# Banded attention stage of a transformer block: another order of the work on four engines

### What is the reference?

```python
# x (1, 1024, 1024) f32; 8 stick-breaking heads, 8 sliding-window heads (2 kv heads) of 64; 32 experts, top 4
h = rms_norm(x, attn_norm)
sb_q, sb_k, sb_v, sw_q, sw_k, sw_v = split(h @ w_in + b_in)
sb = stick_breaking_attention(sb_q, sb_k, sb_v)
sw = sliding_window_attention(sw_q, sw_k, sw_v, rel_bias, sinks)   # query blocks of 128, keys of 2 blocks
mixed = concatenate([rms_norm(sb, sb_out_norm), rms_norm(sw, sw_out_norm)], -1)
x = x + mixed @ w_out + b_out
x = x + moe_ffn(rms_norm(x, ffn_norm), ...)     # router, top 4 of 32, softmax, clamped SwiGLU experts
return rms_norm(x, final_norm)
```

### What does the change do?

On TensorE the second half of the transpose of the expert input (`turn_h2(t, 1)`) goes ahead of the step's projection and attention transpose. On ScalarE the copy of the first half goes to the end of step 16, from step 17, and the copies of the output weights go to the end of a step. On VectorE `places` goes behind `mix_low_part`, `sw_sinks` one step earlier, `sw_rows` ahead of the next unit's `band`, and the low parts of the output weights to the end of a step. The output weights are split one block a step, at steps 2 to 7, 9 and 10. On GpSimd `write_records` goes one step later, behind the queries of that step, and the wait for its transfer one step later too; in the last steps it stays where it was.

```diff
@@ constants
-WO_AT = {2: (0, 1), 3: (2, 3), 5: (4, 5), 6: (6, 7)}
+WO_AT = {2: (0,), 3: (1,), 4: (4,), 5: (5,), 6: (6,), 7: (7,), 9: (2,), 10: (3,)}
+WO_ORDER = [k for step in sorted(WO_AT) for k in WO_AT[step]]
@@ -716,9 +717,12 @@
             k_sw_parts(1)
             for step in range(LAST):
                 if step + 2 < STEPS:
-                    if tile_at(step - 1, 20) is not None:
-                        pool.wait_ge(d_record, 16 * TOPK * (tile_at(step - 1, 20) + 1))
+                    if tile_at(step - 2, 20) is not None:
+                        pool.wait_ge(d_record, 16 * TOPK * (tile_at(step - 2, 20) + 1))
                     q_sw_parts(step + 2)
+                t = tile_at(step - 1, 20)
+                if t is not None and step + 2 < STEPS:
+                    write_records(t)
                 t = tile_at(step, 6)
                 if t is not None:
                     for n in range(2 * t, 2 * t + 2):
@@ -733,7 +737,7 @@
                     rstd(x2_var, t + 1, x2_rstd, col(64 + t), col(56 + t))
                     pool.wait_ge(x2_rstd, t + 1)
                 t = tile_at(step, 20)
-                if t is not None and t < NT - 1:
+                if t is not None and t < NT - 1 and step + 3 >= STEPS:
                     write_records(t)
 
             write_records(NT - 1)
@@ -967,7 +971,7 @@
                 for step in steps:
                     k, half = step // 2, step % 2
                     if t == 0 and half == 0:
-                        pe.wait_ge(wo_split, k + 1)
+                        pe.wait_ge(wo_split, WO_ORDER.index(k) + 1)
                     cols = slice(512 * half, 512 * half + 512)
                     m_h, m_l = mix_high[:, t % 2, k, :], mix_low[:, t % 2, k, :]
                     for a, b, first, last in ((m_h, wo_high, k == 0, False), (m_h, wo_low, False, False),
@@ -1007,6 +1011,9 @@
                 pe.transpose(bank[0:NE, 7, 2 * P:3 * P], gates[:, t, :], ident).then_inc(rank_ready, 1)
 
             def before_turn(step):
+                t = tile_at(step, 17)
+                if t is not None:
+                    turn_h2(t, 1)
                 t = tile_at(step, MIX_TURN)
                 if t is not None:
                     turn(("mix", t, 0))
@@ -1020,9 +1027,6 @@
                 t = tile_at(step, 16)
                 if t is not None:
                     turn_h2(t, 0)
-                t = tile_at(step, 17)
-                if t is not None:
-                    turn_h2(t, 1)
                 t = tile_at(step, 17)
                 if t is not None:
                     router(t)
@@ -1407,15 +1411,11 @@
                 if t >= 2:
                     act.wait_ge(op_ready, t - 1)
                 if t == 0:
-                    act.wait_ge(wo_split, KT)
+                    act.wait_ge(wo_split, max(WO_ORDER.index(k) for k in range(4, KT)) + 1)
                 act.copy(mix_high[:, t % 2, 4 * part:4 * part + 4, :], bank[:, 4 + g % 2, :].rearrange("p (k t) -> p k t", k=4)
                          ).then_inc(mix_high_ready, 1)
 
             def out_stage(step):
-                for k in WO_AT.get(step, ()):
-                    if k % 4 == 0:
-                        act.wait_ge(d_wo[k // 4], 16)
-                    act.copy(wo_high[:, k], wo_sb[k // 4][:, k % 4]).then_inc(wo_high_ready, 1)
                 t = tile_at(step, BAND)
                 if t is not None:
                     sink_term(t)
@@ -1434,11 +1434,16 @@
                     x2_square(t)
                 t = tile_at(step, 17)
                 if t is not None:
-                    h2_turned(t, 0)
                     h2_turned(t, 1)
                 t = tile_at(step, 18)
                 if t is not None:
                     soft_gates(t)
+                for k in WO_AT.get(step, ()):
+                    act.wait_ge(d_wo[k // 4], 16)
+                    act.copy(wo_high[:, k], wo_sb[k // 4][:, k % 4]).then_inc(wo_high_ready, 1)
+                t = tile_at(step, 16)
+                if t is not None:
+                    h2_turned(t, 0)
 
             for u in range(SB, NU):
                 weights(u)
@@ -1820,18 +1825,9 @@
             def out_stage(step):
                 if step == 0:
                     keep_out(SB // 2 - 1)
-                for k in WO_AT.get(step, ()):
-                    dve.wait_ge(wo_high_ready, k + 1)
-                    dve.tensor_tensor(wo_low[:, k], wo_sb[k // 4][:, k % 4], wo_high[:, k], ALU.subtract).then_inc(wo_split, 1)
-                t = tile_at(step, 20)
-                if t is not None:
-                    places(t)
-                t = tile_at(step, BAND)
+                t = tile_at(step, BAND - 1)
                 if t is not None:
                     sw_sinks(t)
-                t = tile_at(step, 5)
-                if t is not None:
-                    sw_rows(t)
                 t = tile_at(step, 6)
                 if t is not None:
                     mix_variance(t, 0)
@@ -1844,6 +1840,9 @@
                 if t is not None:
                     mix_low_part(t, 0)
                     mix_low_part(t, 1)
+                t = tile_at(step, 20)
+                if t is not None:
+                    places(t)
                 t = tile_at(step, 13)
                 if t is not None:
                     residual(t)
@@ -1853,6 +1852,9 @@
                 t = tile_at(step, 15)
                 if t is not None:
                     normed(t)
+                for k in WO_AT.get(step, ()):
+                    dve.wait_ge(wo_high_ready, WO_ORDER.index(k) + 1)
+                    dve.tensor_tensor(wo_low[:, k], wo_sb[k // 4][:, k % 4], wo_high[:, k], ALU.subtract).then_inc(wo_split, 1)
                 t = tile_at(step, 18)
                 if t is not None:
                     routing(t)
@@ -1864,10 +1866,14 @@
             for k in range(TOPK):
                 chain(dve.tensor_copy(index_words[:, :, k, :], token_rows))
             for u in range(SB, NU):
+                if tile_at(u - SB, 5) is not None:
+                    sw_rows(tile_at(u - SB, 5))
                 if u + 1 < NU:
                     band(u + 1)
                 out_stage(u - SB)
             for step in range(STEPS, LAST + 1):
+                if tile_at(step, 5) is not None:
+                    sw_rows(tile_at(step, 5))
                 out_stage(step)
```

### What does the profiler show before the change?

How to read it: one execution, slowest core, us unless ns; L and a number is a source line. 1 busy time by engine, 2 the same in 40 slices (tenths; PEclk the granted TensorE clock), 3 DMA queues, 4 the chain that set the end, 5 groups by cost and what they waited for, 6 DMA issues and landing times.

```text
span 2123.2 us, 37943 instructions
## 1 busy us (share of the span) xinstructions
PE 1996.2 (94%) x11351; PEld 1570.6 (74%) x11352; DVE 1571.8 (74%) x1958; ACT 1397.8 (66%) x1880; POOL 463.5 (22%) x625
## 2 busy tenths in 40 slices
PE   6999999888885999999999999999999999999994
PEld 4788888777773788887787777877876778576583
DVE  5566576756677799997896887887886788685596
ACT  4567777754323688887786776876776677585484
POOL 2212213545431111111111111111111112021013
PEclk9999999889996999999999999999999999999996
DMA  6101020211137899999998998998997899796695
GB/s 222 40 21 31 21 60 21 100 40 61 61 111 245 296 379 369 379 375 346 319 370 286 314 337 289 344 353 279 344 336 260 294 336 339 246 346 238 213 345 195
DMA packets 249636, 507.49 MB, mean 239 GB/s; under 512 B 44502, under 2 KB 61708, under 8 KB 249324
## 3 DMA queue, kind: packets, MB, share of 16 engines
q1 hardware_dynamic: 233948, 463.25, 61.5%
q0 software_dynamic: 15632, 43.53, 8.0%
HBM read 472.09 MB, written 38.55 MB: 240 GB/s over the span
## 4 chain that ended last, share of the span: by engine, by line
PE 81%; DVE 6%; SPq 3%; ACT 3%; DMA 3%; issue 3%; POOL 1%; ACTq 0%; POOLq 0%; DVEq 0%
PE bank L1112 31%; PE bank L1134 16%; PE bank L875 9%; PE bank L1146 7%; PE bank L1163 3%; PE bank L956 2%; PE bank L975 2%; PE bank L903 2%; SPq L511 2%; PE bank L1102 1%; PE bank L1080 1%; PE bank L1118 1%; DMA slot_in<-slot_rows 1%; SPq L522 1%; DMA xg<-h_rows,gather_idx 1%
## 5 line engine op out<-in xcount | busy, mean ns | idle before, releaser
L1943 DVE TENSOR_TENSOR w_low<-gu_w,w_high 128x1024 fp32r<-128x1024 f32 x528 | 618.9, 1222 | 224.3 <-ACT w_high L1479 214.3
L1479 ACT CAST w_high<-gu_w 128x1024 fp32r<-128x1024 f32 x528 | 537.8, 1052 | 242.0 <-PE bank L1134 125.5
L1112 PE MATMUL bank<-w_high,x_high 128*128 128x512 f32 x1056 | 416.6, 395 | 2.1 <-DVE w_low L1943 2.1
L1112 PE MATMUL bank<-w_high,x_low 128*128 128x512 f32 x1056 | 414.3, 392 | 0.0
L1112 PE MATMUL bank<-w_low,x_high 128*128 128x512 f32 x1056 | 413.7, 392 | 0.0
L1943 DVE TENSOR_TENSOR w_low<-dn_w,w_high 128x1024 fp32r<-128x1024 f32 x264 | 315.6, 1227 | 24.1 <-ACT w_high L1479 19.3
L1479 ACT CAST w_high<-dn_w 128x1024 fp32r<-128x1024 f32 x264 | 270.2, 1050 | 24.8 <-PE bank L1112 19.5
L1112 PEld LDWEIGHTS bank<-w_high,x_high 128*128 128x128 f32 x1056 | 199.3, 189 | 45.4 <-DVE w_low L1943 2.8
L1112 PEld LDWEIGHTS bank<-w_high,x_low 128*128 128x128 f32 x1056 | 199.1, 189 | 42.7
L1112 PEld LDWEIGHTS bank<-w_low,x_high 128*128 128x128 f32 x1056 | 199.3, 189 | 41.7
L1134 PE MATMUL bank<-w_high,act_high 128*128 128x512 f32 x528 | 216.5, 410 | 0.0
(11 more groups left out here) (244 smaller groups left out, 3182.2 us busy)
## 6 DMA issues: line engine op xcount, KB each, us to landing
gu_w<-in_w_gate_up SPq DMA_DIRECT2D x528, 512.0 KB, 10.6
dn_w<-in_w_down SPq DMA_DIRECT2D x132, 1024.0 KB, 17.2
w_st<-in_w_in SPq DMA_DIRECT2D x14, 512.0 KB, 3.8
xt<-in_x SPq DMA_DIRECT2D x8, 512.0 KB, 9.2
wo_sb<-in_w_out SPq DMA_DIRECT2D x2, 2048.0 KB, 10.5
x<-in_x SPq DMA_DIRECT2D x8, 512.0 KB, 4.3
residual_rows<-x SPq DMA_DIRECT2D x8, 512.0 KB, 2.6
h_rows<-h SPq DMA_DIRECT2D x8, 512.0 KB, 2.8
```

The lines of the kernel that those rows point to most:

```text
L1112: mm = pe.matmul(bank[:, 2 * h + g, :], a[:, k, :], b, start=False, stop=last)
L1479: act.copy(w_high[:, u % RING, :], src).then_inc(high_ready, 1)
L1943: dve.tensor_tensor(w_low[:, u % RING, :], raw, w_high[:, u % RING, :], ALU.subtract).then_inc(split_ready, 1)
```

### How fast was the old version?

| | before |
|---|---|
| time, median of 3 runs | 2126.07 us (2123.31 to 2126.89) |
| profiled execution, its own time | 2125.05 us |
| span of the profiled execution | 2123.2 us |
| PE busy | 1996.2 us (94%) |
| DVE busy | 1571.8 us (74%) |
| ACT busy | 1397.8 us (66%) |
| POOL busy | 463.5 us (22%) |
| chain that ended last | PE 81%, DVE 6%, ACT 3%, issue 3% |

### Did it help?

New time over old: 0.9867, so faster.

The changed kernel takes 2096.6 us (median of four runs, 2090.2 to 2102.0), the kernel before 2124.7 us (four runs, 2122.6 to 2126.9). The ratio is 0.9867, with a 95% interval of 0.9828 to 0.9905: 28 us or 1.3% faster. The changed kernel's four runs lie at two levels, 2090.2 and 2091.5, and 2101.7 and 2102.0; its profiled execution took 2101.7 us, with a span of 2099.9 us, and so shows 23.3 us of the gain.

What follows compares the result with a forecast made beforehand. Between about 410 and 650 us, four engines hand work over and the last sets each step. Gains of 10, 3 and 3 us sum to 16, less 2 gives 14 net: 2112 us, range 2104 to 2121.

Steps and rivals of the forecast that it cites:

- 10 for the placing: Last tiles, VectorE: `places` delays outputs leaving PSUM; moving it returns 3.3 us a tile in three tiles, 10 us.
- 3 for the second transpose: Before the router: moving it ahead of the projection hides ScalarE's copy, 2.7 us over four waits, about 3 with the tail.
- 3 for the output weights: Stage start: copying one block a step, at its end, returns some 3 of TensorE's 8.8 idle us.
- 2 off for the later records: GpSimd: records land a step later, ahead of queries two steps on; with shorter steps and an unmoved serial tail, 2 us off.
- The forecast named the earlier sinks: ScalarE's sink term waits behind `places`; the change gives `sw_sinks` a step earlier, with no separate time.
- GpSimd takes some back: Later records ahead of queries, and shorter steps, return part of the gain; counted with the serial tail at 2 us.
- The forecast's rival, queries held up by records: Later records delay queries; TensorE waits about 5 us in three tiles: about 2133 us; slower by over 0.2% given 0.04.

### Why the gain was twice the forecast

**The main cause** is that TensorE waits less for what the other engines hand over. Over the eight tiles it is idle 13.4 us instead of 29.1, and busy 149.4 us instead of 160.9, at a granted clock of 0.97 instead of 0.89. The end of the stage takes 2.7 us more, and the stage of 267.9 us became 243.4 us. By parts: placing the expert slots (`places`) behind the low part of a tile's outputs, together with the later record writes, gave 12.5 us of the stage when these two moves alone were made in the kernel before. Putting the sink term and the row sums late again in the changed kernel cost 8.0 us, and splitting the output weights as before cost 3.5 us. The three make 24.0 of 24.5 us, if parts add; those that go through the same queues do not, as the placing shows.

The forecast was 14 us: 10 for the placing, 3 for the second transpose, 3 for the output weights, 2 off for the later records, and nothing of its own for the sink term and the row sums.

**The sinks and the row sums: the step that failed most, a term put at nothing.** The forecast named the earlier sinks and gave them no time beside the placing's; the row sums it did not name. Putting both back cost 8.0 us of the stage. Part of it is in the first four tiles, which have no placing: there the forecast gave 3 us in all, and TensorE was 9.4 us earlier at the same scores, of which this part makes 4.9. The trace with both late shows the path: the row product waits for the next unit's `band` and holds TensorE's values, and ScalarE's high part waits for the sink term.

**The records: the wrong sign.** The forecast said that "GpSimd takes some back" and counted 2 us off. In fact the later records are what makes the placing's move pay in full: with records and placing moved the stage was 7.2 us shorter than with the placing alone, and with only the records put back in the changed kernel it was 14.8 us longer. The forecast's rival, queries held up by records, named the right mechanism on the wrong side of the change: it is what happens without the new order. Placing and records together were put at 8 us and gave 12.5.

**`places` on the path: right in place, wrong in what it needs.** The forecast read that the placing stands between a tile's transposed outputs and their low part, and gave 10 us for moving it, in three tiles. Moved alone, it gave 5.3 us of the stage (6.7 us of the time). The placing then ends later, the records that GpSimd writes behind it end later, and GpSimd's queries stand behind those. So TensorE's waits for the low part (13.5 us before, 4.6 then) came back in part as waits for queries (3.0 us before, 9.1 then). The 3.1 us given for the placing are 2.7 us of it and the sink term behind it (504.88 to 507.94 us in the trace before).

**The clock: a term that was missing.** The forecast took a wait as worth its length. In the last four tiles the idle time fell by 10.3 us (13.8 to 3.5 us), and the busy time by 5.1 us more with it, at a granted clock of 1.00 instead of 0.94. The clock there is 1.00 in all four kernels that are idle for at most 6.5 us, and 0.94 to 0.98 in the four that are idle for 10.2 us or more. In the kernel before, a wait of 3.4 us ended at 509.52 us, and the granted clock was 0.50, the lower level, from 511.0 to 514.2 us. The Trainium skill says, on the page "TensorE: Matmul & The Clock Gate", section "What's actually happening", that the clock passes all pulses or half of them by how busy the array has been. The trace agrees: 12 matmuls of the projection take 2.75 us in the changed kernel at 1.00 and took 3.60 us before, 3.1 us behind the end of that wait. In the first four tiles the clock is no safe part of the gain. It is 0.93 in the changed kernel and 0.83 before, but three kernels with the same instructions there have 0.93, 0.88 and 0.88 and the same length within 0.4 us.

**The output weights: the size right, the mechanism not.** 3 us were forecast, as idle time that comes back, and putting the old split back cost 3.5 us. But with the old split TensorE is idle for less time in the first four tiles, 7.4 us against 9.9, and busy for 66.5 us against 60.7, at a clock of 0.82 against 0.93. The loss is all clock, so that the size came out right is luck.

**The second transpose: no net gain.** The forecast gave 3 us for moving it ahead of the projection. The router's waits, 2.7 us, are gone, but 1.5 us of waits of the second transpose for the first one's copy came. Taking the other parts from the whole leaves 0.5 us for it; the move was not tried alone. Behind the last row product it goes the wrong way: the rest of the stage is 77.9 to 78.0 us in the three kernels without the move and 80.6 to 81.7 us in the five with it. No other single part of the change explains that, since the two kernels with some other part alone have the short rest, and the four with another part taken back the long one. In the trace the second transpose stands 0.68 us for the copy in each of two tiles there, ahead of the projection on which the residual and the choice of experts wait. That makes about 1.4 of the 2.7 us, an estimate from these two waits; the other 1.3 us are open.

**Not explained in full.** The medians differ by 28 us and the two profiled executions by 23.3 us, with 1.9 us of those behind the stage and 3.1 us against the changed kernel ahead of it. Of the changed kernel's faster executions there is no profile. The same instructions ahead of the stage ended between 398.4 and 407.3 us in eight profiled executions, with granted clocks of 0.90 to 1.00 in stretches of 50 us, which is a larger spread than the 4.8 us that are missing.

### What carries over to other kernels?

Where a late result goes through several in-order engines, follow each moved piece to the next engine that issues work behind it. Here a move off one queue paid in full only when what depends on it moved back in the next queue too (5.3 us alone, 12.5 us for both), and undoing one part at a time shows that coupling (11.7 and 14.8 us). Give every moved piece a time of its own: the one that got none was worth 8.0 us. Price a wait of TensorE by its length and by the matmuls behind it at the lower clock, and before a higher clock is counted as gain, see whether it differs between executions with the same instructions. Where executions differ ahead of the change, compare the stage and not the whole.

### What did the runs show of the hardware?

Operations of VectorE that read two tiles in SBUF took about 2 us longer where they ran into one of GpSimd that does the same. In the changed kernel `normed` took 3.40 us where it ran into GpSimd's addition of the bias. This is GpSimd's timeline (start us, us, engine, line, operation) and then VectorE's, of that moment:

```profile
539.69 2.71 POOL L709 TENSOR_TENSOR x<-x,bout_bc 128x1024 f32<-128x1024 f32 x1
```

```profile
538.95 1.21 DVE L1739 SCALAR_TENSOR_TENSOR o_row<-o_row,st,mix_bc 128x512 f32<-128x512 f32 x1
540.09 3.40 DVE L1767 SCALAR_TENSOR_TENSOR h<-x,st,ffn_bc 128x1024 f32<-128x1024 f32 x1
```

Before the change the bias (2.83 us from 527.74 us on) ran into the scaling of the row ahead of it, which takes 0.75 us where nothing runs beside it (586.80 us), and `normed` had its own time:

```profile
528.26 2.86 DVE L1734 SCALAR_TENSOR_TENSOR o_row<-o_row,st,mix_bc 128x512 f32<-128x512 f32 x1
531.04 1.27 DVE L1762 SCALAR_TENSOR_TENSOR h<-x,st,ffn_bc 128x1024 f32<-128x1024 f32 x1
```

Each such collision costs VectorE about 2 us. The kernel before has five of them in its eight tiles and the changed kernel three, so the new order removed two and moved others. In the last four tiles before, three lie in the chain of waits, and one less is there in the changed kernel and in the one with only placing and records moved; how much of their gain that is was not separated. The Trainium skill, page "SBUF — State Buffer", section "Who interferes with whom", says that an operation of VectorE with two inputs in SBUF contends with one of GpSimd that reads SBUF, and that one of them blocks. The trace agrees with it: 1.27 us became 3.40 us, which is more than the 2.71 us of the other operation and less than both together.
